# A decoder trunk on eight cores: the order of the first step's loads is changed

**Trace summary.** One profiled execution on the slowest core, in us unless ns is written; L12 is line 12 of the kernel. 1 busy time (PEld: TensorE's weight loads), 2 busy tenths in 40 slices (PEclk: granted clock), 3 DMA queues, 4 the chain that ended last, 5 costly groups with the idle time before them and its releaser, 6 DMA issues.

```text
span 2800.1 us, 36601 instructions; the slowest of 8 cores (2768.8 to 2800.1 us)
## 1 busy us (share of the span) xinstructions
PE 2671.5 (95%) x12628; PEld 1236.0 (44%) x12628; DVE 1349.5 (48%) x2044; ACT 895.8 (32%) x1421; POOL 219.6 (8%) x206
## 2 busy tenths in 40 slices
PE   5879999999979999999998899999999799999998
PEld 1444444444444444444444444444444444444443
DVE  2775435533465433554454653454443654445434
ACT  3554113212345311332244621232123552123113
POOL 2300000010130000000000000000000000000000
PEclk9999999999997899999999999999999999999999
DMA  9376557564556656677566566485545564538551
GB/s 213 100 173 127 84 73 151 78 90 76 107 135 172 90 69 77 118 140 127 82 124 181 147 106 85 70 181 75 77 90 136 131 155 72 81 63 168 81 76 61
DMA packets 256465, 310.90 MB, mean 111 GB/s; under 512 B 13984, under 2 KB 208672, under 8 KB 254112
## 3 DMA queue, kind: packets, MB, share of 16 engines
q0 software_dynamic: 172784, 168.44, 44.1%
q1 hardware_dynamic: 83504, 140.12, 15.9%
HBM read 415.89 MB, written 61.08 MB: 170 GB/s over the span
## 4 chain that ended last, share of the span: by engine, by line
PE 87%; DVE 5%; ACT 3%; DMA 3%; issue 2%; POOL 0%; DVEq 0%; ACTq 0%; another core or an unknown queue 0%; SPq 0%; POOLq 0%
PE ps L335 32%; PE ps L345 31%; PE ps L324 8%; PE ps L256 6%; PE ps L301 4%; PE ps L294 2%; PE ps L241 2%; DMA W<-w_in 2%; PE ps L273 1%; DVE X L542 1%; DVE VF L568 1%; ACT GP L844 1%; DVE ST L555 1%; DVE X L550 0%; DMA gad<-GP 0%
## 5 line engine op out<-in xcount | busy, mean ns | idle before, releaser
L345 PE MATMUL ps<-VF,W 128*128 128x512 bf16 x4096 | 897.4, 380 | 3.4 <-DVE VF L610 3.4
L335 PE MATMUL ps<-H,W 128*128 128x512 bf16 x4096 | 899.2, 381 | 0.0
L872 ACT ACTIVATE RT<-ps 128x512 f32<-128x512 f32 x512 | 305.7, 597 | 1174.8 <-PE ps L335 1152.1
L345 PEld LDWEIGHTS ps<-VF,W 128*128 128x128 bf16 x4096 | 400.9, 98 | 492.8 <-issue 23.0
L335 PEld LDWEIGHTS ps<-H,W 128*128 128x128 bf16 x4096 | 402.1, 98 | 487.9 <-issue 19.7
L610 DVE TENSOR_TENSOR VF<-ps,RT 128x512 bf16<-128x512 f32 x512 | 353.6, 691 | 509.4 <-ACT RT L872 509.0
L621 DVE TENSOR_TENSOR X<-ps,X 128x512 f32<-128x512 f32 x512 | 354.1, 692 | 499.6 <-PE ps L345 499.3
L256 PE MATMUL ps<-H,W 128*128 128x512 bf16 x1024 | 241.9, 392 | 49.7 <-DVE U L503 27.8
L775 ACT ACTIVATE SQN<-X 128x512 bf16<-128x512 f32 x320 | 192.3, 626 | 268.5 <-DVE X L621 148.9
L1009 POOL DMA_DIRECT2D W<-w_ff x128 | 111.9, 875 | 1837.0 <-PE ps L335 661.7
L480 DVE SCALAR_TENSOR_TENSOR H<-X,PV,NSD 128x512 bf16<-128x512 f32 x256 | 179.3, 745 | 49.7 <-ACT NSD L786 49.4
(11 more groups left out here) (69 smaller groups left out, 1186.5 us busy)
## 6 DMA issues: line engine op xcount, KB each, us to landing
W<-w_ff POOLq DMA_DIRECT2D x128, 1024.0 KB, 11.7
X<-xT SPq DMA_DIRECT2D x24, 1024.0 KB, 13.9
W<-w_out POOLq DMA_DIRECT2D x16, 1024.0 KB, 11.8
xsd<-X SPq DMA_DIRECT2D x16, 1024.0 KB, 6.7
X<-xsd SPq DMA_DIRECT2D x16, 1024.0 KB, 13.7
outT<-X SPq DMA_DIRECT2D x16, 1024.0 KB, 13.5
W<-w_in POOLq DMA_DIRECT2D x14, 1024.0 KB, 13.1
tapd<-X SPq DMA_DIRECT2D x8, 1280.0 KB, 8.0
```

The costliest lines, as they stand in the source:

```text
L335: ins = mm(bank(b), lhsT=W[:, slot(r), dc, (hc % 4) * 128:(hc % 4 + 1) * 128], rhs=H[:, dc, tsl(t)], start=(dc == 0), stop=(dc == 7))
L345: ins = mm(bank(b), lhsT=W[:, slot(r), hc, (dco % 4) * 128:(dco % 4 + 1) * 128], rhs=Fb[:, t % 2, hc, :], start=(hc == 0), stop=(hc == 7))
L872: activation(out=RT[:, r % 4, :], in_=bank(place["ps_ff1", s, q, t, hc]), func=AF.Relu).then_inc(*up("relu", s, q, t, hc))
```

**Starting point.**

| | us |
|---|---|
| timed, median of 3 | 2786.43 |
| timed, lowest | 2785.72 |
| profiled execution's own time | 2801.15 |
| its span on the slowest core | 2800.1 |
| span of the fastest of the eight | 2768.8 |
| TensorE matmul busy on the slowest core | 2671.5 (95%) |
| VectorE busy | 1349.5 (48%) |
| ScalarE busy | 895.8 (32%) |
| GpSimd busy | 219.6 (8%) |

**Reference program.**

```python
for l in range(2):
    h = rms_norm(x, norm1_g[l])
    u_a, v_a, val_b, gate_b = split(h @ w_in[l], 4)       # 512 columns each
    u = gelu(u_a); v = layer_norm(gelu(v_a))
    a = u * (tril(w_s) @ v + b)                           # chunks of 128 positions, 4 heads
    g = val_b * sigmoid(gate_b)
    c = silu(group_layer_norm(causal_conv31(g) + conv_b)) # depthwise, 4 groups
    x = x + concat([a, c]) @ w_out[l]
    h = rms_norm(x, norm2_g[l])
    x = x + relu(h @ w_ff1[l])**2 @ w_ff2[l]
x = rms_norm(x, final_g)
```

**Change tried.** In the first step, GpSimd asks for the value and gate weights in two halves of 256 columns each instead of four quarters of 128. It asks for the table of taps once x tile 1 has landed, for the V weights once tile 2 has, and for the U weights and the first output weights once tile 3 has. SyncE asks for x tile 1 once the first halves have landed, for tiles 2 and 3 once the second halves have, and for the table PT (spatial weights and biases) after tile 3 instead of ahead of it.

```diff
         def weight_ready(s, r, quarter=None):
             if s == 0 and r < 2:
-                pe.wait_ge(*at("wq%d_%d" % (r, quarter)))
+                pe.wait_ge(*at("wq%d_%d" % (r, quarter // 2)))
...
-        def fill_quarters():
-            for q in range(4):
+        def fill_halves():
+            for q in range(2):
                 for r, cg in ((0, 2), (1, 3)):
-                    src = w_in[0:D, cg * 512 + q * 128:cg * 512 + (q + 1) * 128].rearrange("(kc p) c -> p kc c", p=128)
-                    gp.dma_start(out=W[:, r, :, q * 128:(q + 1) * 128], in_=src).then_inc(*up("wq%d_%d" % (r, q), by=16))
+                    src = w_in[0:D, cg * 512 + q * 256:cg * 512 + (q + 1) * 256].rearrange("(kc p) c -> p kc c", p=128)
+                    gp.dma_start(out=W[:, r, :, q * 256:(q + 1) * 256], in_=src).then_inc(*up("wq%d_%d" % (r, q), by=16))
...
-        fill_quarters()
-        for r in (R_V, R_U, 4):
-            fill(0, r)
+        fill_halves()
         gp.memset(MASK[:], 1.0).then_inc(*up("mask0", 0))
...
+        pool.wait_ge(*at("xl1_7"))
         gp.dma_start(out=TAPS[:].rearrange("p a s -> p (a s)"), in_=tp_d).then_inc(*up("taps", by=16))
         gp.memset(ONESJ[:], 0.0).then_inc(*up("onesj", 0))
...
+        pool.wait_ge(*at("xl2_7"))
+        fill(0, R_V)
+        pool.wait_ge(*at("xl3_7"))
+        fill(0, R_U)
+        fill(0, 4)
         pool.wait_ge(*at("pt"))
...
         x_first(0)
         dma(out=PV[:], in_=pv_d).then_inc(*up("pv", by=16))
+        for r in range(2):
+            sp.wait_ge(*at("wq%d_0" % r))
         x_first(1)
+        for r in range(2):
+            sp.wait_ge(*at("wq%d_1" % r))
         x_first(2)
+        x_first(3)
         dma(out=PT, in_=pt_d).then_inc(*up("pt", by=16))
-        x_first(3)
         sp.wait_ge(*at("wmn"))
```

**After the run.** The edit hardly moved the run time (-0.45%).

The changed kernel is faster by half a per cent: the ratio to the kernel before is 0.9955, with a 95% interval of 0.9941 to 0.9970. The times behind it are 2772.32, 2772.32 and 2774.26 us, against 2785.72, 2786.43 and 2789.49 us. A second measure is finer: the mean span of a core is 2778.8 us before (60 dies) and 2765.8 us after (9 dies), give or take 0.5 and 1.2 us (twice the standard error): 13.0 us less. The spans before come from executions taken later, beside the experiments; the ratio, which doesn't use them, stands for 12.5 us.

A forecast was written before the change was run, and what follows sets the result against it. TensorE was taken as the limit over nearly the whole span, transfers in the first step. Starting tile 2's sums some 13 us earlier, less 2 us for clock and tables, gave 2775 us, with 2766 to 2784 holding 8 times in 10.

The forecast's parts named there:

- The path: First step: without competing transfers, TensorE's sums for x tile 2 start some 13 us earlier; afterwards the order is unchanged.
- the landing of x tile 2: First step, x queue: at about 304 GB/s a 2.1 MB tile needs 6.9 us, so tile 2 lands by 43 us.
- The halves: Gate and value weights, first step: 2.1 MB need some 17 us, less if halves cost less per byte.
- The start: TensorE's sums for x tile 2: they start at about 54 us instead of 66.68, some 13 us earlier.
- The 2 us taken off: After the first step: 2 us deducted from the gain for a low clock and for tables.
- The way to the other side: Tables land about 78 us, SyncE issues U's first spread past 96 instead of 92.98, convolution starts later: 2790 us.

**Why the prediction held in its mechanism, and which terms were mis-sized.**

The forecast was 2775 us, some 11 us less than before. It said: the first step is bound by transfers; taking the competing transfers away brings the start of TensorE's sums of squares for x tile 2 forward by 13 us, to 54 us; 2 us of that are lost again; the rest stays to the end. The path was right. The step that failed is the landing of x tile 2, put at 43 us: it was squared only at 48.0 us, and the sums started at 57.8 us. Two more terms were off the other way, and that the total still came out near is in part luck.

**The main cause.** In the first step two things have to be in the core's memory before the work can flow: the second halves of the gate and value weights, which the third and fourth of tile 0's four groups of gated projections need, and x tile 2, whose squares stand in ScalarE's queue ahead of the sigmoids of these groups. VectorE finishes tile 1's normed input H behind these sigmoids, TensorE runs tile 1's first gated group on H, and then come the sums for tile 2. The later of the two sets the start of these sums. Before the change it was the weights: they released matmuls until 60.5 us in the mean of the eight cores, and the sums started at 69.5 us. After it, no matmul waited for them, tile 2 was squared at 48.0 us, and the sums started at 57.8 us, 11.7 us earlier. The projections of V, which follow the gated ones, then started 11.4 us earlier (89.4 against 100.9 us), and the mean span of a core fell by 13.0 us (2778.8 to 2765.8 us). So the gain is made in the first 60 us.

**No single part makes it.** With the halves alone, the span fell by 5.7 us: the weights still came last, at 51.1 us. With halves and later tables, but the x tiles asked for at once, it fell by 7.7 us: the weights were last, at 49.7 us, since the x tiles still shared the engines with them. With halves and the x tiles asked for in turn, but the later weights and the tables asked for early, it rose by 2.9 us: the gate and value weights were in time, but V, U and output weights and the tables filled the gap in which the x tiles waited to be asked for, and tile 2 was squared only at 61.5 us. Holding back the x tiles thus pays here only together with holding back what comes behind the weights. On top of the halves the x tiles' waits alone cost 8.6 us (mean span 2781.7 less 2773.1), asking later for the later weights and the tables alone gives 2.0 us, give or take 1.2 (2773.1 less 2771.1), and both give 7.3 us (2773.1 less 2765.8).

**The halves.** The forecast had said only that halves may need less per byte. They are worth 4.1 us in the whole change (with quarters in it the mean span is 2769.9 us), and 5.7 us alone. The queue's own time is of that size: for the same 9.04 MB in the first 200 us, the weights' queue takes 35.3% of the engines in the mean of the cores before, and 32.7% with the halves alone. That is 2.6% of 200 us, or 5.3 us. Packets under 512 B in the first 60 us fell from 8924 on core 5 before to 621 on core 6 after:

```profile
DMA packets 14610, 13.21 MB, mean 220 GB/s; under 512 B 8924, under 2 KB 10219, under 8 KB 14480
```

```profile
DMA packets 9612, 12.71 MB, mean 212 GB/s; under 512 B 621, under 2 KB 5265, under 8 KB 9489
```

The Trainium skill, on its page "DMA: Bandwidth & Descriptors" (section Specifications), gives 512 B as the least transfer for the full rate. A row of a quarter is 128 bf16 numbers where it is written, or 256 B, and one of a half is 512 B, so the trace agrees with the page in direction. The row that is read, in f32, grows along with it, from 512 B to 1 KB, and no run tells the two apart; nor did any take pieces larger than halves in this place.

**The landing of x tile 2 was mis-sized.** The forecast put tile 1 at about 35 us, tile 2 at 43 us and the sums for tile 2 at about 54 us. In the mean, tile 1 was squared at 34.8 us, tile 2 at 48.0 us, and the sums started at 57.8 us. Tile 2 was not asked for late: at 30.9 us in the mean, when the second halves had landed, which the forecast had put at about 35 us. The estimate for it was one tile at 304 GB/s, the x queue's rate while it is busy, as if nothing else were on its way. But the taps, let go when tile 1 has landed, and tile 3, asked for right behind tile 2, shared the engines with it, and the last piece of tile 2 kept ScalarE waiting for 3.28 us on core 0. The queues of core 0 after the change, from 34 us, when tile 1 had landed, to 47 us, when the last piece of tile 2 was squared (packets, MB, share of the 16 engines):

```profile
q1 hardware_dynamic: 1232, 2.25, 66.6%
q0 software_dynamic: 144, 0.66, 29.3%
```

The weights' queue (q0) carried only the taps in that stretch, 0.66 MB. Up to 47 us the x queue (q1) had moved 7.16 MB, of which tiles 0 to 2 and a small table are 6.4, so some 0.7 MB of tile 3 were among its 2.25. At the stretch's 224 GB/s these 1.4 MB are an estimated 6 us, enough for the delay. No run left them out, so that tile 2 would have come earlier by as much is not shown.

**The start was mis-sized as well, in the other direction.** The forecast measured its gain from the slowest core's own row, 66.68 us, as if that core were typical. It was one of the earliest in this stage; the mean of the eight is 69.5 us. The two errors, of 3.8 and 2.8 us, nearly cancelled by luck: 11.7 us instead of 13.

**The 2 us taken off were not lost.** They stood for a low clock and for tables. The whole 13.0 us, not 11, stood in the mean span at the end. On core 0, the two stretches from 50 to 70 us after the change (stretch, its length, busy times, granted clock as a share of 2.4 GHz, share of the transfer engines, which can pass 1 in this view, GB/s) are:

```profile
50.00:60.00 10.00, 7.74 (x19) 2.70 (x21) 4.34 (x7) 0.63 (x2) 1.75 (x2) 0.53 1.04 223
60.00:70.00 10.00, 10.00 (x47) 4.57 (x47) 2.00 (x3) 9.12 (x14) 1.52 (x1) 1.00 1.17 187
```

and the stretches from 40 to 50 us and from 60 to 70 us on that core before:

```profile
40.00:50.00 10.00, 4.57 (x11) 1.65 (x12) 0.00 (x0) 0.60 (x1) 1.52 (x1) 0.50 1.23 222
...
60.00:70.00 10.00, 7.44 (x22) 2.79 (x22) 2.19 (x4) 1.30 (x3) 0.00 (x0) 0.66 1.14 169
```

Both kernels have such a stretch near the lower of the two clock levels, 1.2 GHz (granted 0.53 and 0.50), behind a TensorE that had stood idle for 7.58 and 12.15 us, so it is no cost of the change: over the first 110 us the granted clock is 0.92 before and 0.95 after in the mean of the eight cores.

**The way to the other side did not come about.** The fear was that the table PT, asked for last, would land at about 78 us and push the first spread of U (the convolution's data, on its way out of the core and back) past 96 us. On core 6, the slowest, PT's mask ran at 62.80 us, its reload was issued until 75.5 us, and the spread was issued at 90.01 us, when its own data were ready. PT had thus landed by 62.8 us, and some 14 us of slack were left.

**What to carry to other kernels.**

Where a first stage waits for transfers, list what has to land before the first point at which every engine can run on, and find which item is last: that one sets the time, and once it is quick, the next one does (here first the weights, at 60.5 us, then x tile 2, at 48.0 us). Hold back everything that is not on the list as well: holding back one stream only hands its share to whatever else is queued, and here the kernel that did so was 2.9 us slower than the one before, although its weights came in halves. Compare such stages core by core, or in the mean over the cores, since here the cores of one execution differ by 9 to 10 us in the stage before and after, nearly as much as the change gives.

**What the runs showed of the hardware that was not expected.**

An x tile asked for when the later weights were queued on the other queue took about 24 us from the ask to its last square (on core 0 asked for at about 22 us, squared at 45.66 us), against about 12 us when they were held back. From 22 to 46 us on core 0 the x queue moved 2.69 MB beside 2.18 MB on the weights' queue in the first case, and 4.63 MB beside 1.09 MB in the second. With both queues busy, neither comes first. The Trainium skill says so on its page "DMA: Bandwidth & Descriptors" (section Queues, rings and completion order): each transfer engine takes turns between the queues that have work for it. The trace agrees in so far as both queues moved on side by side, with tile 1 squared at 46.4 us in the mean against 34.8 us; it doesn't show the turns themselves.

With quarters in the whole change the eight cores spread most: the sums for tile 2 started between 55.7 and 69.0 us, against 61.9 to 64.7 us with the halves alone. On the two latest cores SyncE could ask for x tile 2 only at 37.6 and 39.2 us, when the last quarters had landed, on the others at 32.3 to 36.0 us. Why these two were so late isn't settled.
